# Delta-rule inverse and attention: two phases made one, with TensorE's products interleaved

## What was changed

`delta_rule` and `attend` become one function, `mix_heads`, with one block. Dictionaries say which of attention's products follow which half step: scores, transposes of the exponents and values of a head, and the sample's fills. The inverse's first product has two banks instead of four, the second has one instead of four; the other banks go to the scores (two), the transposes (one), the values' sum (one) and the fills (one). Scores are made for one head at a time, where before two heads on two row halves alternated. Exponents and their transposes have one buffer each instead of two, and ScalarE takes both halves of the transposes, where VectorE took one. The biases have two places instead of six. The keys' products on GpSimd and their sums on VectorE are cut into four parts. The burst of matmuls at attention's start (`keep_clock`) is gone. The norm and gate of the delta output stand behind the state chain, at the end of the block, and the first four weight loads are issued when the last half step is done. The instructions of the state chain are those of before.

```diff
-def delta_rule(nc, m):
...
+def mix_heads(nc, m):
...
+        X_BANK, Z_BANK, TURN_BANK, SCORE_BANK, OUT_BANK, SIDE_BANK = 0, 2, 3, 4, 6, 7
+        GRAM_BANK = (0, 1, 2, 3, 6, 7)
+        out, bank = ps[:, OUT_BANK, 0:DW], ps[:, SIDE_BANK]
+        scores_out = ps[:, SCORE_BANK:SCORE_BANK + 2].rearrange("p b n -> p (b n)")
...
+        SCORES = {5 * h - 2: h for h in range(1, H)}
+        EXPONENTS = {5 * h - 1: h for h in range(1, H)} | {0: 0}
+        TURNS = {5 * h + part: (h, part) for h in range(1, H) for part in range(2)} | {1: (0, 0), 2: (0, 1)}
+        VALUES = {5 * h + 2: h for h in range(1, H)} | {3: 0}
+        FILLS = {2: "q", 3: "v", 4: "ab", 5: "xs", 6: "dx", 9: "o", 15: "peak", 17: "top", 20: "den"}
...
+                for h in range(2):
+                    load_bias(sp, m, h, m.bias[h], m.bias_in[h])
...
+                for h in range(2, H):
+                    sp.wait_ge(maxed, h - 1)
+                    load_bias(sp, m, h, m.bias[h], m.bias_in[h])
...
+                sp.wait_ge(maxed, H)
+                sp.wait_ge(pv_done, H)
+                sp.wait_ge(z_done, STEPS)
+                for n in range(PRELOADED):
+                    m.stream.load(sp, n)
...
                 for k in range(STEPS):
                     act.wait_ge(x_done, k + 1)
-                    act.copy(columns(x, k % UNITS), ps[:, k % 4]).then_inc(x_copied, 1)
+                    act.copy(columns(x, k % UNITS), ps[:, X_BANK + k % 2]).then_inc(x_copied, 1)
+                    if k in TURNS:
+                        take_turned(*TURNS[k])
+                    if k in EXPONENTS:
+                        exponents(EXPONENTS[k])
+                    if FILLS.get(k) in ("q", "v", "ab", "xs", "o"):
+                        empty(FILLS[k])
+                    if k == 18:
+                        act.wait_ge(shifted, 2)
+                        act.activation(s_p[:], s_p[:], ACT.Exp).then_inc(p_done, 1)
+                        act.activation(m.s_own[:], m.s_own[:], ACT.Exp).then_inc(p_done, 1)
+                empty("y")
...
+                act.wait_ge(o_copied, 2)
+                wait_emptied(act, "o")
+                act.activation(sq[:], y_delta, ACT.Square).then_inc(squared, 1)
+                root(act, small, eps_ready).then_inc(rooted, 1)
...
-                    dve.copy_predicated(unit(inv, k % UNITS), over(k // UNITS + 1), by_unit(4 + k % 4)).then_inc(t_added, 1)
+                    dve.copy_predicated(unit(inv, k % UNITS), over(k // UNITS + 1), by_unit(Z_BANK)).then_inc(t_added, 1)
...
+                def shift(h):
+
+                    dve.wait_ge(scores_done, h + 1)
+                    dve.wait_ge(bias_masked, h + 1)
+                    if h >= 1:
+                        dve.wait_ge(turned, 2 * h)
+                    dve.tensor_tensor_reduce(scored_rows[:], scores_out, m.bias[h][:], -SCALE, 3e38,
+                                             ALU.add, ALU.min, neg_max[:, h:h + 1]).then_inc(maxed, 1)
...
+                first_level(0)
+                first_level(1)
+                shift(0)
+                for n in range(2, UNITS):
                     first_level(n)
-                for k in range(STEPS):
-                    add_level(k)
-                    if k < STEPS - UNITS:
-                        turn_level(k)
+                for k in range(1, STEPS + 1):
+                    add_level(k - 1)
+                    if k in SCORES:
+                        shift(SCORES[k])
+                    if k <= STEPS - UNITS:
+                        turn_level(k - 1)
+                    if FILLS.get(k) in ("dx", "peak", "top", "den"):
+                        empty(FILLS[k])
+                    if 11 <= k <= 14:
+                        sum_keys(k - 11)
+                    if k == 14:
+                        dve.wait_ge(keys_summed, 4)
+                        step(dve.tensor_tensor(s_p[:], s_p[:], m.s_logf[:], ALU.add))
+                        step(dve.tensor_reduce(peak[:], s_p[:].rearrange("p g h -> p h g"), AX_X, ALU.max))
+                        dve.tensor_tensor(peak[:], peak[:], m.s_own[:], ALU.max).then_inc(peaked, 1)
+                    if k == 19:
+                        dve.wait_ge(p_done, 2)
+                        dve.tensor_reduce(s_den[:], s_p[:].rearrange("p g h -> p h g"), AX_X, ALU.add).then_inc(den_summed, 1)
+                    if k == 26:
+                        empty("values")
+                        dve.wait_ge(exp_done, H)
+                        dve.reciprocal(total[:], total[:]).then_inc(recip_done, 1)
+                    if k == 28:
+                        dve.wait_ge(recip_done, 1)
+                        dve.wait_ge(pv_done, H)
+                        dve.tensor_tensor(y_rows[:].rearrange("p (h d) -> p h d", h=H), out.rearrange("p (h d) -> p h d", h=H),
+                                          total[:].unsqueeze(2).broadcast_to([P, H, HD]), ALU.mult).then_inc(recip_done, 1)
                 scale_rows(0)
...
+                dve.wait_ge(summed, 1)
+                step(dve.tensor_scalar(small[:, 0], ps[:, 6, 0:PAIRS * OWN], 1.0 / HD, RMS_EPS, ALU.mult, ALU.add))
+                dve.sem_inc(eps_ready, 1)
+                step(inverse_root(dve, step, small, rooted))
+                by_root = small[:, 1].rearrange("p (i t) -> p i t", i=PAIRS)
+                dve.scalar_tensor_tensor(out=y_delta, in0=y_delta, scalar=m.cols_b[:, NORM_B_G:NORM_B_G + 1], in1=by_root,
+                                         op0=ALU.mult, op1=ALU.mult).then_inc(normed, 1)
...
-                    if k >= 4:
-                        pe.wait_ge(x_copied, k - 3)
+                    if k >= 2:
+                        pe.wait_ge(x_copied, k - 1)
                     for j in range(EACH):
                         for p in range(2):
-                            last = pe.matmul(ps[half(p), k % 4, j * HD:(j + 1) * HD], lt(n)[half(p), j], unit(inv, n)[half(p), j],
-                                             start=True, stop=True)
+                            last = pe.matmul(ps[half(p), X_BANK + k % 2, j * HD:(j + 1) * HD], lt(n)[half(p), j],
+                                             unit(inv, n)[half(p), j], start=True, stop=True)
                     last.then_inc(x_done, 1)
...
-                    if k < 2:
-                        pe.wait_ge(lt_done, k + 5)
-                    if k >= 4:
-                        pe.wait_ge(t_added, k - 3)
+                    if k == 0:
+                        pe.wait_ge(lt_done, 3)
+                    else:
+                        pe.wait_ge(t_added, k)
                     for j in range(EACH):
                         for p in range(2):
-                            last = pe.matmul(ps[half(p), 4 + k % 4, j * HD:(j + 1) * HD], unit(inv_t, n)[half(p), j],
+                            last = pe.matmul(ps[half(p), Z_BANK, j * HD:(j + 1) * HD], unit(inv_t, n)[half(p), j],
                                              unit(x, n)[half(p), j], start=True, stop=True)
                     last.then_inc(z_done, 1)
...
+                def scores(h):
+
+                    if h >= 1:
+                        pe.wait_ge(maxed, h)
+                    for b in range(2):
+                        last = pe.matmul(ps[:, SCORE_BANK + b], m.own[half(h % 2), W_QC + h // 2, HALO:HALO + P],
+                                         m.full[half(h % 2), T_KC + h // 2, b * 512:(b + 1) * 512], start=True, stop=True)
+                    last.then_inc(scores_done, 1)
+
+                def turn(h, part):
+
+                    pe.wait_ge(exp_done, h + 1)
+                    if h == 0 and part == 0:
+                        pe.wait_ge(lt_done, 4)
+                    else:
+                        pe.wait_ge(pt_copied, 2 * h + part)
+                    for b in range(4):
+                        last = pe.transpose(ps[:, TURN_BANK, b * P:(b + 1) * P],
+                                            scored_rows[:, (4 * part + b) * P:(4 * part + b + 1) * P], m.ident[:])
+                    last.then_inc(turned, 1)
+
+                def values(h):
+
+                    pe.wait_ge(pt_copied, 2 * h + 2)
+                    if h == 0:
+                        pe.wait_ge(lt_done, UNITS)
+                    for b in range(NC):
+                        last = pe.matmul(out[:, h * HD:(h + 1) * HD], pt[:, b], m.vtok[:, b, h * HD:(h + 1) * HD],
+                                         start=(b == 0), stop=(b == NC - 1), skip_group_check=True)
+                    last.then_inc(pv_done, 1)
...
+                scores(0)
                 for n in range(0, UNITS, 2):
                     gram(n, n + 1)
                 for k in range(STEPS):
                     lower_times_t(k)
+                    if k in TURNS:
+                        turn(*TURNS[k])
+                    if k in VALUES:
+                        values(VALUES[k])
+                    if k in SCORES:
+                        scores(SCORES[k])
+                    if k in FILLS:
```

(134 more changed lines are left out.)

525 lines of the change are left out of this document (168 added, 357 removed).

## What the kernel has to compute

```python
# gated delta rule, per chunk of 64 tokens and head
lower = where(strict, (k * beta) @ k.T * decay, 0)
tmat = inverse(lower + eye)                      # 64x64, one per chunk and head
u, w = tmat @ (v * beta), tmat @ (k * beta * exp(gcum))
# scan over the 16 chunks
v_new = u - w @ S
o = (q * exp(g)) @ S + qk @ v_new
S = S * exp(g_last) + (k * exp(g_last - g)).T @ v_new
y_b = rmsnorm(o) * silu(z)
# forgetting attention, prompt: a block of 128 queries per core, 1,024 keys
s = q @ k.T / sqrt(64) + cq[:, None] - ck[None]  # causal
o_f = softmax(s) @ v
# sample token: the same over 8 gathered pages of 128 old keys, and one delta step
y = concat([y_a, y_b, y_c]) @ w_out
```

## Baseline

| what | value |
| --- | --- |
| time, median of 3 | 588.71 us (587.76 to 589.09) |
| profiled execution: its time, its span | 583.67 us, 581.9 us |
| TensorE busy / VectorE / ScalarE / GpSimd | 523.5 / 258.9 / 168.2 / 130.0 us |
| gram | 258.9 to 263.7 us |
| inverse | 263.7 to 329 us |
| state chain | 329 to 362 us |
| attention | 362 to 423 us |
| output projection and norms, then feed-forward | 423 to 454 us, 454 to 582 us |
| feed-forward's 128x129 matmuls (L2069, L2057) | 76.7 + 40.9 us for 672 + 352 records, clock 0.97 |
| masked copy of a unit on VectorE (L1337), its transpose (L1342) | 0.73 us, 0.71 us |
| shift, with the row's maximum (L1906); exponents (L1850) | 1.22 us; 1.15 us |
| norm of the delta output: statistics, table load, root | 0.56, 1.28, 0.53 us |
| and reciprocal, five small operations, gate | 2.59, then 0.57 + 0.56 + 0.36 + 0.57 + 0.62, then 0.88 us |

### Its profile

One profiled execution on the slowest core, in us unless ns is written; L12 is line 12 of the kernel. 1 busy time (PEld: TensorE's weight loads), 2 busy tenths in 40 slices (PEclk: granted clock), 3 DMA queues, 4 the chain that ended last, 5 costly groups with the idle time before them and its releaser, 6 DMA issues. The chain is left out here.

```text
span 581.9 us, 13567 instructions; the slowest of 8 cores (574.7 to 581.9 us)
## 1 busy us (share of the span) xinstructions
PE 523.5 (90%) x5987; PEld 494.2 (85%) x5987; DVE 258.9 (44%) x548; ACT 168.2 (29%) x298; POOL 130.0 (22%) x111
## 2 busy tenths in 40 slices
PE   1999898799999799987999898779989999999993
PEld 1899597799998799886999887359987999999992
DVE  3864259545447760139777464263305310110114
ACT  4653443123314213673232243324012201000002
POOL 0360279211111382543121021650000000000000
PEclk9999996799999799958999999776569999999997
DMA  8681044111111524000333000950059999999300
GB/s 205 206 198 50 24 115 107 39 37 37 37 36 45 137 73 108 24 13 2 118 106 112 6 4 12 313 133 2 0 189 294 309 303 301 303 305 306 116 1 36
DMA packets 60274, 69.29 MB, mean 119 GB/s; under 512 B 6003, under 2 KB 52640, under 8 KB 60213
## 3 DMA queue, kind: packets, MB, share of 16 engines
q1 hardware_dynamic: 57611, 63.73, 36.8%
q0 software_dynamic: 2304, 4.22, 3.3%
q10 hardware_dynamic: 302, 0.49, 0.2%
HBM read 67.19 MB, written 1.31 MB: 118 GB/s over the span
## 5 line engine op out<-in xcount | busy, mean ns | idle before, releaser
L859 PE MATMUL pc_main<-h_hi,in_whi 128*128 128x342 f32 (+1 forms) x320 | 81.7, 329 | 11.2 <-POOL in_wlo L697 4.9
L859 PE MATMUL pc_main<-h_lo,in_whi 128*128 128x342 f32 (+1 forms) x320 | 79.8, 323 | 0.0
L859 PE MATMUL pc_main<-h_hi,in_wlo 128*128 128x342 f32 (+1 forms) x320 | 79.3, 321 | 0.0
L697 POOL TENSOR_TENSOR in_wlo<-in_raw,in_whi 128x1024 fp32r<-128x1024 f32 x21 | 54.6, 2605 | 107.9 <-ACT in_whi L872 107.8
L2069 PE MATMUL mf_ps<-mf_h,st_raw 128*128 128x129 f32 x672 | 76.7, 274 | 0.0
L2069 PEld LDWEIGHTS mf_ps<-mf_h,st_raw 128*128 128x128 f32 x672 | 75.8, 191 | 0.0
L859 PEld LDWEIGHTS pc_main<-h_hi,in_whi 128*128 128x128 f32 x320 | 60.5, 206 | 12.9 <-issue 6.8
L859 PEld LDWEIGHTS pc_main<-h_lo,in_whi 128*128 128x128 f32 x320 | 61.7, 207 | 0.2 <-issue 0.2
L859 PEld LDWEIGHTS pc_main<-h_hi,in_wlo 128*128 128x128 f32 x320 | 61.3, 206 | 0.0
L2057 PE MATMUL mf_ps<-mf_hid,st_raw 128*128 128x129 f32 x352 | 40.9, 275 | 0.0
L2057 PEld LDWEIGHTS mf_ps<-mf_hid,st_raw 128*128 128x128 f32 x352 | 40.1, 192 | 0.0
(11 more groups left out here) (410 smaller groups left out, 835.0 us busy)
## 6 DMA issues: line engine op xcount, KB each, us to landing
in_raw<-in_w_in SPq DMA_DIRECT2D x22, 512.0 KB, 4.4
st_raw<-in_w_gate SPq DMA_DIRECT2D x11, 1024.0 KB, 14.7
st_raw<-in_w_up SPq DMA_DIRECT2D x11, 1024.0 KB, 16.5
st_raw<-in_w_down SPq DMA_DIRECT2D x11, 1024.0 KB, 14.8
ld_x<-in_x_rows SPq DMA_DIRECT2D x8, 512.0 KB, 6.9
st_raw<-in_w_out SPq DMA_DIRECT2D x4, 1024.0 KB, 9.4
bias<-c_rows SPq DMA_DIRECT2D x6, 512.0 KB, 4.2
wv_raw<-in_w_in SPq DMA_DIRECT2D x8, 195.0 KB, 7.9
```

The source lines that it names most:

```text
L697: pool.tensor_tensor(ring.lo[s % ring.RAW][:], ring.raw[s % ring.RAW][:], ring.hi[s % ring.HIGH][:].bitcast(F32), ALU.subtract).then_inc(w ...
L859: last = pe.matmul(main[s % 2][:, g, 0:width], a[s % len(a)][:, k], c[:, k, cols], start=(k == 0 and n == 0), stop=(k == KD - 1 and n == 2))
```

## Forecast, written ahead of the run

TensorE was taken to bound the inverse; inverse and attention, 65.3 + 61.0 = 126 us, would become 97 + 5 + 3 + 12 + 1 = 118, 8 us less: 580 us, range 566 to 591.

## Timing with the edit

New time over old: 1.0154, so slower.

| | before | changed |
| --- | --- | --- |
| median | 588.9 us (587.76 to 591.49, 4 runs) | 603.69 us (597.75 to 659.6, 4 runs) |
| ratio to the kernel before | 1 | 1.0154, 95% interval 1.0094 to 1.0213 |
| profiled execution: span of the slowest core | 581.9 us | 596.0 us |
| mean span of the eight cores | 578.9 us | 590.1 us |

The kernel became slower by 1.5%, about 9 us. The changed kernel's median also holds executions in which one die ran at a lower clock; the ratio leaves those out and rests on two others of it, 597.75 and 598.87 us.

A forecast was written before the change was run, and what follows sets the result against it.

The forecast's parts named there:

- TensorE bounds the inverse, attention runs at a low clock: Inverse: 65.3 us, TensorE busy 60.5 at clock 0.97; attention: 61.0 us, busy 52.4 at clock 0.67.
- The moved products take 32 us at full clock: Attention's products put into the inverse: transposes 5.5, values 8.5, scores 10.3, sample's values 4, small ones 3.5; 32 us.
- One bank costs 5 us, mostly at the start: Inverse's second product, one bank instead of four: 5 us at the start, behind VectorE's first levels, first scores and shift.
- the copy hides in the steady state: Inverse's steady state: the 0.73 us copy and two hand-overs hide behind a half step of 1.09 us.
- Waits within the steps cost 3 us: Inside the inverse's steps: waits for maxima, exponents and the sample's peak, 3 us.
- The norm stands alone at the end, 12 us: End of the block: delta output's norm, hidden before, stands alone; operations 8.5 us, with copies and hand-overs 12.
- The state chain stays: State chain, between inverse and attention in the kernel before: its 33 us stay.
- The strongest way to the other side, 18 us from waits for the single bank, 598 us: Inverse: each of 30 steps waits 0.6 us as VectorE's added work delays copies; chance of slower 0.16.

## Review

### Why the prediction was wrong

It forecast 580 us; the ratio says about 598. The main cause of the slowdown is that TensorE was already full in the inverse, so what was put there was paid for almost in full, and it was more than forecast. The moved products occupy 39.5 us in the inverse and the first head's scores 3.75 us ahead of it, 43.2 us; with one kind of them, the products with the values, made twice, the inverse took 12.7 us more for 11.8 us of products, and 9.7 us more where the low clock held for the same 3.4 us. Of the 59.2 us that attention's phase took, 16 were left as a possible gain, and four other things took more than that: 12.1 us from the last output of the state chain to the next block, 4.1 us in the state chain, 9.7 us more in the inverse, 1.5 us more at the start. The sum is 70.6 us for 59.2, or 11.4 us; the mean span of the cores grew by 11.2 in these two executions, and the ratio stands for 9 us (5.5 to 12.5).

Point by point:

- *TensorE bounds the inverse, attention runs at a low clock.* Right. The clock in the inverse stayed at 0.95 of full speed with attention's products in it, against 0.67 in the phase that they left.
- *The moved products take 32 us at full clock.* This is the step that failed, by 11 us of the 19 between forecast and trace. (The rest is mostly the state chain, 4.1 us for none, and waits and pauses at the start and in the inverse, 11.2 us for 8.) It took the feed-forward's 0.115 us for 129 columns and priced records with fewer columns lower. The values (64 columns) took 11.8 us and not 8.5, or 0.12 us a record; the sample's values (6 columns) 5.8 and not 4, 0.12 us a record too; the transposes 7.5 and not 5.5; the small products 4.6 and not 3.5. A record whose weights have 128 columns took some 0.11 us to the next one of its group (median), with 6, 64 and 128 columns alike, and 0.2 us where a 64x64 product came next. The scores took 13.5 us and not 10.3: the first head's 3.75 us at the low clock account for somewhat under 2 us of that, and the other heads' records took 0.49 us and not 0.43. In the phase of before the 24 records of all heads, two heads side by side on two row halves, were done within 9.0 us at a clock of 0.67. That pairing was given up with the banks. The Trainium skill, "TensorE: Matmul & The Clock Gate", section "LDWEIGHTS (loading the stationary operand)", gives P / 1.2 ns for loading weights of P columns, whatever the contraction, which is an estimate of 107 ns for 128 columns. The 0.11 us within the groups agree with a bound of that size.
- *One bank costs 5 us, mostly at the start.* With the fewer banks alone, the inverse of the kernel before grew by 9.6 us. Copy (0.72 us) and half step (1.16 us) then follow one another, and a step takes 2.06 us and not 1.87; with the start this is 6.9 us on cores 4 to 7. On cores 0 to 3 it is 12.4 us, as seven steps beside GpSimd's gathers take 2.9 us. The claim that the copy hides in the steady state was wrong there: the half step of 1.09 us that it was set against is a mean with the waits of the start in it, and two half steps took 1.87 us. But in the changed kernel attention's products fill the ring: with two banks for the second product and one for the first its inverse fell by 2.9 us only. That this is near the 5 us is luck.
- *Waits within the steps cost 3 us.* Near in size, 3.6 us, but only in part by the waits named: idle time in the inverse went from 5.0 to 8.6 us. The sample's peak is 2.5 us of it, the exponents 0.4, and some 1.6 us are the pauses of cores 0 to 3 beside the gathers, which the forecast did not have. Some 6 us more are in the inverse's own products (59.6 to 65.9). From the records: 25 of them stand ahead of a product of attention and took 0.144 us each until the next started, not 0.031, which is 2.8 us; 156 instead of 61 ran at the low clock, at 0.056 us, which is 2.4. The low clock is not the main cause: the core where it held for 3.4 us, as before, still took 112.8 us.
- *The norm stands alone at the end, 12 us.* Right, 12.1 us. Without norm and gate 4.1 us stayed, so 8 us are the norm and 4.1 the change of blocks, and the kernel's ratio fell to 1.0065.
- *The state chain stays.* Wrong by 4.1 us, a term put at nothing. The instructions are the same, but the first weight loads now run beside it, and TensorE stood still for 2.4 to 3.9 us there. With these loads issued behind the chain it took 32.5 us again.
- *The strongest way to the other side, 18 us from waits for the single bank, 598 us.* The side was right and the reason wrong: 2.9 us came back when this bank was doubled. That its 598 us are what was measured is luck.

### What to carry to other kernels

Work that moves from a stage where an engine is half idle to one where the same engine is full gains only what the first stage wasted on it; so first sum what the engine must do in both stages, and then see what else is left uncovered. Price small matmuls by records of the same weight shape and not by their columns, and ask which pairs that ran side by side are given up. Look at what the phase that goes away was hiding: here an 8 us norm on VectorE and four weight loads, which then met a chain of short products.

### What was not expected of the hardware

- Bulk loads slowed an engine that touches none of their data. While 4 MB of weights came in, TensorE stood still for 3.7 us on core 7 in a chain that reads only the core's own memory, and the chain was 32.5 us on all cores without them. The Trainium skill, "Runtime: NRT & Kernel Launch", section "Instruction fetch mechanics", says that each engine's instructions come in blocks of 16 KiB over a DMA queue of its own, and that crossing a block is mostly hidden. The trace has such packets of 16 KB among the loads, and all 18 pauses of TensorE in the eight cores' chains end 1.3 to 1.6 us after one has landed, so here the fetch seems not to have been hidden; that it was the wait is argued from these times, as no run changed it alone.
- A bank that is the only one of its kind made the step of two half steps 2.06 us long instead of 1.87 where TensorE had nothing else to do, 6.9 us for the inverse on cores 4 to 7; where attention's products stood in the steps, a second bank gave 2.9 us back.
- TensorE was held up beside GpSimd's gathers on four of the eight cores and not on the others: in the kernel before with the fewer banks, seven steps of cores 0 to 3 took 2.9 us instead of 2.06. In the changed kernel with one bank for the first product and two for the second, run on another chip, it was cores 4 to 7 that had such pauses. The cause is open.
- A switch from the 64x64 products to one of attention's costs 0.11 us on TensorE (0.144 less 0.031), 25 times over, and the way back some 0.09 us (0.205 less 0.112).
